# Moving two loads ahead of the output weights in a two-layer attention encoder

**Trace summary.** One profiled execution on the slowest core, in us unless ns is written; L12 is line 12 of the kernel. 1 busy time (PEld: TensorE's weight loads), 2 busy tenths in 40 slices (PEclk: granted clock), 3 DMA queues, 4 the chain that ended last, 5 costly groups with the idle time before them and its releaser, 6 DMA issues.

```text
span 449.2 us, 7229 instructions; the slowest of 8 cores (435.4 to 449.2 us)
## 1 busy us (share of the span) xinstructions
PE 396.6 (88%) x2654; PEld 368.8 (82%) x2654; DVE 265.2 (59%) x680; ACT 240.5 (54%) x465; POOL 170.5 (38%) x136
## 2 busy tenths in 40 slices
PE   7589999699989999979999998997859886898893
PEld 5589988699979999978899997995748786888772
DVE  4596557367754356563436775455654575577774
ACT  4567681564454274352347445437531668667743
POOL 1334653440027276013408001533380097556460
PEclk9988999989999999998999999997978899969898
DMA  7994501611033231052032104436920557732001
GB/s 236 333 340 142 175 14 41 215 76 48 1 116 109 94 113 19 1 188 95 0 139 96 50 1 128 112 111 136 301 79 1 188 201 268 250 125 94 2 2 47
DMA packets 16115, 52.63 MB, mean 117 GB/s; under 512 B 1856, under 2 KB 3904, under 8 KB 16080
## 3 DMA queue, kind: packets, MB, share of 16 engines
q1 hardware_dynamic: 15936, 52.14, 35.4%
q10 hardware_dynamic: 144, 0.03, 0.1%
HBM read 51.61 MB, written 0.56 MB: 116 GB/s over the span
## 4 chain that ended last, share of the span: by engine, by line
PE 62%; DVE 14%; DMA 9%; ACT 7%; issue 4%; SPq 2%; DVEq 0%; ACTq 0%
PE J L686 44%; PE T L928 6%; PE PV L997 4%; PE S L976 4%; DMA X<-in_x_rows 4%; DMA HK<-in_c_square 3%; SPq L620 2%; DVE hT L865 1%; DMA BIAS_B<-cum_forget 1%; PE PV L1216 1%; PE PV L1009 1%; DMA cum_forget<-fl 1%; ACT W L625 1%; DVE W L630 1%; DVE QD L781 1%
## 5 line engine op out<-in xcount | busy, mean ns | idle before, releaser
L630 POOL TENSOR_TENSOR W<-WRAW,W 128x1024 fp32r<-128x1024 f32 x45 | 108.8, 2437 | 128.9 <-ACT W L625 128.4
L686 PE MATMUL J<-W,hT 128*128 128x256 f32 x912 | 125.7, 294 | 0.0
L686 PEld LDWEIGHTS J<-W,hT 128*128 128x128 f32 x912 | 117.7, 199 | 0.2
L686 PE MATMUL J<-hT,W 128*128 128x512 f32 (+2 forms) x576 | 102.1, 336 | 0.0
L686 PEld LDWEIGHTS J<-hT,W 128*128 128x128 f32 x576 | 91.4, 192 | 7.5
L933 ACT ACTIVATE PT<-T 128x512 fp32r<-128x512 f32 (+1 forms) x72 | 33.8, 512 | 69.4 <-PE T L928 69.3
L625 ACT ACTIVATE W<-WRAW 128x1024 fp32r<-128x1024 f32 x48 | 49.0, 1049 | 0.2
L937 DVE TENSOR_TENSOR PT<-T,PT 128x512 fp32r<-128x512 f32 (+1 forms) x72 | 39.1, 580 | 7.7 <-ACT PT L933 7.4
L928 PE MATMUL T<-identR,L 128*128 128x128 f32 x232 | 35.0, 289 | 6.8 <-DVE yT L937 4.7
L686 PE MATMUL J<-WR,yT 128*128 128x512 f32 x144 | 40.3, 428 | 0.5 <-DVE yT L937 0.5
L722 ACT ACTIVATE KX<-J 64x512 fp32r<-64x512 f32 (+1 forms) x32 | 16.8, 526 | 43.2 <-DVE J L766 43.0
(11 more groups left out here) (143 smaller groups left out, 521.0 us busy)
## 6 DMA issues: line engine op xcount, KB each, us to landing
WRAW<-in_w_in SPq DMA_DIRECT2D x48, 512.0 KB, 4.6
WRRAW<-in_w_out SPq DMA_DIRECT2D x16, 512.0 KB, 4.9
xt<-in_xt SPq DMA_DIRECT2D x8, 512.0 KB, 10.9
XN<-in_x_rows SPq DMA_DIRECT2D x8, 512.0 KB, 12.0
BIAS_B<-cum_forget SPq DMA_DIRECT2D x8, 512.0 KB, 4.8
HK<-in_ext_bias SPq DMA_DIRECT2D x8, 192.0 KB, 3.9
WVFRAW<-in_w_first SPq DMA_DIRECT2D x2, 528.0 KB, 6.6
X<-in_x_rows SPq DMA_DIRECT2D x1, 1024.0 KB, 17.7
```

Of the source, the lines that this page charges most:

```text
L630: eng.tensor_tensor(parts[LO], raw, parts[HI].bitcast(F32), ALU.subtract)\
L686: mm = nc.tensor.matmul(J[gr.g % 3][:, 0:width(gr)], lhsT, rhs, start=(m == 0), stop=(m == per - 1))
```

**Old kernel.**

| what | before |
|---|---|
| time, median of 3 runs | 449.16 us (447.39 to 450.14) |
| profiled execution, its time and its span | 450.97 us, 449.2 us |
| spans of the 8 cores | 435.4 to 449.2 us, core 7 slowest |
| busy PE, DVE, ACT, POOL | 88%, 59%, 54%, 38% of the span |
| DMA, mean over the span | 117 GB/s |
| in 311.4 to 318 us, core 7 | DMA engines busy 0.89 at 117 GB/s |
| in 318 to 324 us, core 7 | DMA engines busy 0.95 at 375 GB/s |
| third output weight block, issue to landing | 6.2 us |
| bias tables HKS (768 KB), issue to landing | 13.9 us |
| residual rows X1 (1024 KB), issue to landing | 17.7 us |

**Reference program.**

```python
def layer_ab(x, norm_g, w_in, rel_bias, f_bias, w_out):
    h = rms_norm(x, norm_g)
    qa, ka, va, qb, kb, vb, f_logit, gate = split_cols(h @ w_in, [...])
    ya = chunked_relbias_attention(...)     # 8 heads, banded, bias by distance
    yb = forgetting_attention(...)          # 8 heads, causal, log forget gates
    y = concatenate([ya, yb]) * silu(gate)
    return x + y @ w_out                    # x: the residual rows

def layer_c(x, norm_g, w_in, sinks, w_out): # sliding window, sinks, rope
    ...
    return x + y @ w_out
```

**Change tried.** The load of the bias tables, which followed the issue of weight block TAIL + 2, and the load of the residual rows, which stood at step 2 of the last window, move to the place right behind the last projection group of layer 0, ahead of block TAIL + 2 and the blocks behind it. The residual rows become two loads with a semaphore each, own tile first. In the table that paces the hi and lo splits, one entry moves from step 2 to step 0.

```diff
-OTHER_LOADS_US = {("mic", WINDOWS - 1, 2): 3.0, ("mic", WINDOWS - 1, 4): 3.0}
+OTHER_LOADS_US = {("mic", WINDOWS - 1, 0): 3.0, ("mic", WINDOWS - 1, 4): 3.0}
...
-                    dve.wait_ge(s_xr, 16)
+                    dve.wait_ge(s_xr[gr.i], 16)
...
                 for item in ITEMS:
                     what = item[0]
-                    if what == "load":
+                    if what == "group" and item[1].g == PROJECTED - 1 and item[2] == 1:
+                        sp.wait_ge(s_proj, PROJECTED)
+                        first = EXT * (WINDOWS // 2 - 1) * HB + CLIP + 1 - P
+                        sp.dma_start(HKS[:], bass.AP(ext_bias.tensor, ext_bias.offset + first,
+                                                     [[1, P], [EXT, HB], [1, 384]])).then_inc(s_hks, 16)
+                        for i in (1, 0):
+                            sp.dma_start(X1[:, i, :], x_rows[P * (T0 + i):P * (T0 + i) + P, :]).then_inc(s_xr[i], 16)
+                    elif what == "load":
...
                         load_w(item[1])
-                        if item[1] == TAIL + 2:
-                            first = EXT * (WINDOWS // 2 - 1) * HB + CLIP + 1 - P
-                            sp.dma_start(HKS[:], bass.AP(ext_bias.tensor, ext_bias.offset + first,
-                                                         [[1, P], [EXT, HB], [1, 384]]))\
-                                .then_inc(s_hks, 16)
...
-                        if (w, k) == (WINDOWS - 1, 2):
-                            sp.wait_ge(s_proj, PROJECTED)
-                            sp.dma_start(X1[:], x_rows[P * T0:SEQ, :].rearrange("(i p) c -> p i c", p=P)).then_inc(s_xr, 16)
```

More of the change, by code:

```diff
@@ L579, in build_trunk @@
         s_y = sem("y_written")
-        s_xr = sem("residual_loaded")
+        s_xr = [sem(f"residual_loaded{i}") for i in range(OWN)]
         s_tail = sem("layer1_tables_loaded")
```

**Outcome.** New time over old: 1.0087, so slower.

| | before | with the change |
|---|---|---|
| time, median of 11 runs each, on the same chip | 450.14 us | 454.21 us |
| ratio to before, 95% interval | | 1.0087, 1.0059 to 1.0115 |
| profiled execution, its time and its span | 450.97 us, 449.2 us | 451.76 us, 449.9 us |
| spans of the 8 cores in it | 435.4 to 449.2 us | 438.6 to 449.9 us |
| median span of the cores of each die | 440.3, 442.2 us | 444.7, 444.2 us |

The change makes the kernel about 0.9% slower. (Ratios here leave disturbed executions out, so they are not exactly the quotient of the medians.)

What follows compares the result with a forecast made beforehand. Around 304 to 333 us the slowest core was taken as bound by load-queue delivery, not TensorE. Minus 6.5 us of VectorE waits, plus 5.5 to 7.5 us of ScalarE wait, gave about 0 to plus 1 us: 449.5 us, range 444 to 454.5.

Steps and rivals of the forecast that it cites:

- Both of VectorE's waits go, 6.5 us at most: On the slowest core, VectorE's waits of 4.56 us for residual rows and 1.92 us for bias tables should go.
- The tables take about 10 us, the rows 3 more, and the third block's first half lands at 317 to 319 us: In the load queue, the third weight block stands behind 1.8 MB; its first half lands near 317 to 319 us, an estimate.
- A new wait of 5.5 to 7.5 us for ScalarE, of which TensorE can fill a part: ScalarE wants the half at 311.41 us, copies behind it; TensorE fills part with next scores, VectorE's corrections stand behind the copies.
- The sum is 0 to plus 1 us: On the slowest core, minus 6.5 us for waits removed, plus 5.5 to 7.5 us for ScalarE's new wait.
- Cores without the wait for the rows only lose, but they have slack: On cores that did not wait for the residual rows, the change brings only loss, but slack covers it; no size given.
- the likeliest case (within 1%): Whole kernel's time stays within 1% of before: chance 0.45, against 0.25 for faster and 0.30 for slower by over 1%.

**Why the prediction was right in its mechanism and low in its size.**

The main cause: with 1.8 MB of tables and residual rows ahead of it, the first half of the third output weight block lands 10 to 15 us after the loads begin. ScalarE comes to it in program order, to write its hi part (the "split" of this half), and waits 3.4 to 7.5 us for it on all eight cores (none before), with the copies for the output projection behind it; TensorE then stands idle for 3.2 to 8.2 us. Moving that one split back in ScalarE's list, with every load left in the changed order, took the ratio from 1.0087 to 1.0003 and the mean span of the eight cores from 445.4 to 441.0 us; the same move in the kernel before brought only 0.8 us (441.3 to 440.5). Issuing that block ahead of tables and rows gave 0.9956.

- **Both of VectorE's waits go, 6.5 us at most.** Right. Its 4.56 us for the residual rows and 1.92 us for the bias tables are gone on the slowest core, and no core waits for the rows.
- **The tables take about 10 us, the rows 3 more, and the third block's first half lands at 317 to 319 us.** Right: the tables landed 10.3 us after issue, the second residual tile 2.9 us behind them (at 318.2 us against 315.3), and the block at 320.0 us in an execution whose loads began 1.1 us later than in the profile before.
- **A new wait of 5.5 to 7.5 us for ScalarE, of which TensorE can fill a part.** Right on the slowest core: 7.45 us. TensorE filled little of it: it stood idle 7.84 us.
- **The sum is 0 to plus 1 us.** This held for the core it was made on. From the first load after the last projection to the end of the program core 7 took 145.35 us before (449.2 less 303.85) and 144.94 us after (449.9 less 304.96). To TensorE's first transpose of the finished residual rows, which closes the stretch that the change touches, it took 48.4 and 48.7 us.
- **Cores without the wait for the rows only lose, but they have slack.** This is the step that failed. The first half is true: over the eight cores the median of that stretch went from 42.6 to 47.2 us. The slack, which put the price of these cores at nothing, was read off one execution, and it belongs to no core: core 3 began the stretch at 297.5 us in the profile before and ended at 436.1 us, but began at 304.1 us in the profile after and ended at 449.5 us. Before, a late start alone did not make a core the slowest: cores 1, 2, 5 and 7 began behind 303 us and ended at 442.3, 443.7, 446.5 and 449.2 us, core 7 last, with the longest waits. After the change all three cores that began behind 304 us (1, 3 and 7) ended at 449.5 to 449.9 us. The spans of the cores in the executions that the ratios count (42 of the kernel before, 9 with the change) confirm it: ordered from the fastest to the slowest core, each of the eight places moved up by 3.6 to 4.8 us, the slowest from 447.9 to 451.7 us on average. A price paid by all eight cores raises the largest of eight, even where the core that was slowest in one profile pays nothing more. The execution profiled before was also longer than most (449.2 us where the mean of the slowest core is 447.9) and the one after shorter (449.9 against 451.7), so that core 7 comes out even is in part an accident of two executions.
- **The two residual tiles.** They had no term in the sum. Without any move of the loads they gave a ratio of 0.9945, so the moved order itself costs about 1.4%, more than 1.0087 shows.
- **The time.** 449.5 us was forecast and 454.21 us measured, with a ratio of 1.0087, inside the likeliest case (within 1%). The forecast range ended at 454.5 us; that it held the result by 0.3 us is luck, since the term that makes up the 4 us was put at nothing.

One thing the forecast did not consider is that the gain can be had only once, while the delays add. With the tables alone moved ahead the kernel took 448.09 us (0.9960), and with the rows alone moved ahead 445.39 us (0.9918), both with the rows in two tiles; the two moves together cost 0.9%. Either one alone already left no wait for the rows, so the second had nothing more to remove there, and ScalarE's wait for the block grew from at most 2.15 us (rows alone) and 4.31 us (tables alone) to 7.45 us. These two ratios and the 0.9945 of the tiles alone are not told apart by their intervals, but each is below 1 and far from 1.0087. The mean span of the cores tells more: 439.9 us with the tiles alone, 439.6 with the rows ahead, 441.3 with the tables ahead, 445.4 with both.

That the engine does not step over a late operand agrees with the Trainium skill, PSUM — Partial Sum Buffer, section "Engine vs sequencer instructions": the queues of ScalarE, VectorE and GpSimd are strictly first in, first out. The trace here shows it: TensorE had finished the transposes that the copies read by 313.6 us, but the copies start at 320.97 us, right behind the split that waited until 320.01 us. That is 16.0 us after the loads began; with that split moved behind them, on the same core, they began 8.1 us after.

**What to carry to other kernels.**

A load moved ahead in a shared queue is paid for by every load behind it, so look up the first consumer of the load that is displaced, and what stands behind that consumer in its engine's program order: this is the price, not the bytes. If a queue order must change, move the consumer in its engine's list too; here that took back the loss against the kernel before (1.0087 to 1.0003), though not what the two tiles alone had brought (0.9945). Test the parts of a change one by one: here a helpful part hid some of the price of the other. With eight cores and the slowest deciding, sum a change over all cores, not on the slowest one of a single profile.

**What was not expected of the hardware.**

The four bias tables are slow to load: with them in front of the queue (306 to 312 us) 99 GB/s moved with the DMA engines 0.74 busy, and 330 GB/s with 1.01 where weights moved (318 to 324 us). The 768 KB of tables landed 10.3 us after issue; at 330 GB/s, as an estimate, 768 KB would move in 2.4 us. Their load takes rows of 1,536 bytes, each one element (4 bytes) further on in memory than the row before. The Trainium skill, DMA: Bandwidth & Descriptors, section "How a descriptor splits into AXI transactions", says that a piece that does not start on a 256-byte boundary is fetched from the boundary below, and that the bytes before its start are not used but still cost beats of the transfer. By it, as an estimate, a row of six blocks of 256 bytes would be fetched as seven, far from the factor of three between 99 and 330 GB/s. What else slows this load is open: no run here separates the short rows, their overlap in memory, and the loads of several cores at the same time.

The stall also cost TensorE speed. Its granted clock was 0.63 from 312 to 318 us and 0.50 (the 1.2 GHz level) from 318 to 324 us, where it had been busy 2.35 and 1.21 of 6 us; it was back at 1.00 (2.4 GHz) from 330 us. The nine matmuls that began at 324.95 us took 3.37 us, nine of the same kind at 330.09 us 2.34 us. Before the change the wait for the rows cost in the same way, later:

```profile
330.00:336.00 6.00, 2.77 (x9) 2.42 (x10) 5.83 (x11) 1.62 (x4) 4.97 (x2) 0.69 0.01 2
334.18 4.19 PE L686 MATMUL J<-WR,yT 128*128 128x512 f32 x9
```

The clock was 0.69 from 330 to 336 us, where TensorE was busy 2.77 of 6 us, and nine such matmuls from 334.18 us took 4.19 us. That may be part of why core 7 came out even; no run separates it.
